# The second MLP matrix converted to bf16 beside the input projection of block 1, in 16 square pieces, in place of 8 pieces of whole rows beside the first MLP matrix

## The chip, the cores and the metric

One Trainium2 chip, all 8 cores. Each core computes two of the 16 sequences by itself; the cores exchange nothing. The time is the device time in microseconds (us) of the slowest core, lower is better.

## What is computed

One layer of a residual block on x (16, 2048, 1024) with a condition vector c. Cut to what matters here:

```
mod = silu(c) @ W_ada + b_ada          # shift1, scale1, gate1, shift2, scale2, gate2
h   = modulate(rms_norm(x), shift1, scale1)
P   = h @ w_in                         # 5552 columns: queries, keys, values, gates of two branches
y_a = gated linear attention (4 heads, chunked state recurrence) @ gla_w_o
y_b = latent attention (16 heads, q = .. @ w_uq, k,v = .. @ w_ukv, chunk-causal) @ mla_w_o
x   = x + gate1 * ((sigmoid(gA) * y_a + sigmoid(gB) * y_b) @ w_out)
h2  = modulate(rms_norm(x), shift2, scale2)
x   = x + gate2 * (relu(h2 @ mlp_w1)^2 @ mlp_w2)     # w1 1024x4096, w2 4096x1024
```

All inputs are float32. The kernel multiplies the weights in bf16.

## The kernel before

**Blocks and stages.** Each core goes through 8 blocks of 512 tokens (`BLOCKS`, n = 0 to 7). A block is a chain of stages: NS:0 (norm of x), T:0 (transposes), Wa (latent and value columns of the input projection), Wb (gate columns g, query and key columns of the linear attention), QG (latent up-projections, and the linear attention itself), A (attention), Mg (merge of the branches), WO (output projection), NS:1 and T:1 (second norm), F1 (first MLP matrix and the squared relu) and F2 (second MLP matrix). `plan()` lists groups of streams; `order()` interleaves the ticks of the streams in a group (`TICKS` says how many each has), and each engine's program issues its instructions in that one order. So A(1) runs beside F2(0), and QG(1) beside F1(0). Each engine's queue is in order; a stage that has no instruction on an engine takes no time there.

**The matrices in HBM.** TensorE can't use the float32 weights, so the kernel has a stream CV and some lines in RT that copy each matrix once, from float32 to bf16, from HBM to HBM (`win_s`, `wgo_s`, `w1_s`, `w2_s` and so on). These copies are DMAs that GpSimd issues (line L1536, helper `convert`). They run on DMA queue q0 ("software_dynamic"). CV:0 runs beside QG(0), CV:1 (w_out and w1) beside A(0), CV:2 (w2) beside QG(1) and F1(0). The profile's names cut digits away: `w_s<-mlp_w` is `w1_s<-mlp_w1` or `w2_s<-mlp_w2`, and `sb_slot<-w_s` is a load of either.

**Slots.** SyncE loads the bf16 weights from HBM to five buffers in SBUF, `slot0` to `slot4`, 512 KB each, used in turn (L402, queue q1, "hardware_dynamic"). A slot's next load is issued when TensorE has finished the product that last read it (`FREE_AT`), and in the fixed order of SyncE's program; its DMAs queue behind each other. From Wb(1) on that order is: two loads each for win_g half 0 and half 1, win_q 0, win_q 1, win_k (two), wukv, w1 0, w1 1, wuq 0, w1 2, w1 3, wuq 1, w1 4 and so on. In Wb a pair of 512-column loads feeds 32 matmuls; a load of 256 columns (win_q, w1) feeds 16. A load may start only when all copies of its matrix have landed:

```
sp.wait_ge(*at("cv_" + w, 0))
SP.dma_start(out=weights(n, w, i), in_=VIEW[w, i]).then_inc(*up("slot%d" % (k % NSLOT), (n, w, i), 16))
```

w2 is first loaded for F2(0), which comes after QG(1) and F1(0).

**Lines of TensorE in this part of the program.** L646 transposes the normed input, L653 are the products with win_m, win_v, win_g and win_k, L685 and L698 small steps, L659 the products with win_q and (from QG on) w1, L710 and L713 the cumulative sums beside win_k, L727, L730 and L733 the products with wukv that open QG, L745 those with wuq, L752 the transposes of q, L764, L775 and L782 the linear attention, L884 the products with w2 that open A(1) with F2(0). GpSimd's lines here: L1615 to L1628 rotary tables and the rotated key (in Wa), L1642 to L1646 the rotation of q (in QG), L1684 the square of the relu (F1), L1664 and L1673 merge and residual.

Of the kernel before, what the change touches and what calls it, by code (L numbers as in the profile page):

```python
# [44 lines left out]
def plan():  # L45

    g = [[[("RT", 0)]], [[("NS:0", 0)]], [[("T:0", 0)]], [[("Wa", 0)]], [[("Wb", 0)]],
         [[("QG", 0)], [("AD", 0)], [("CV:0", 0)]]]
    for n in range(LAST + 1):
        first = [[("A", n)]]  # L50
        if n > 0:
            first.append([("F2", n - 1)])
        else:
            first.append([("CV:1", 0)])
        if n < LAST:
            first.append([("NS:0", n + 1)])
        g.append(first)
        g.append([[("Mg", n)]])
        if n < LAST:
            g.append([[("T:0", n + 1)]])  # L60
        g.append([[("WO", n)]])
        if n < LAST:
            g.append([[("Wa", n + 1)], [("NS:1", n)]])
            g.append([[("T:1", n)]])
            g.append([[("Wb", n + 1)]])
            g.append([[("QG", n + 1)], [("F1", n)]] + ([[("CV:2", 0)]] if n == 0 else []))
        else:
            g += [[[("NS:1", n)]], [[("T:1", n)]], [[("F1", n)]], [[("F2", n)]]]
    return g


def order():

    seq = []
    for group in plan():
        at = []
        for k, stream in enumerate(group):
            keys = [(s, n) for s, n in stream for _ in range(ticks(s, n))]
            phase, length = PHASE.get(stream[0][0], (0.5, 0))
            at += [((i + phase) / (len(keys) + length), k, i, key) for i, key in enumerate(keys)]  # L80
        seq += [key for _, _, _, key in sorted(at)]
    return seq
# [20 lines left out]
class Table:  # L103
# [8 lines left out]
    def up(self, name, key, by=1):  # L112

        self.count[name] = self.count.get(name, 0) + by
        self.value[(name, key)] = self.count[name]
        return self.sem[name], by
# [53 lines left out]
def build(known=None):  # L170
# [4 lines left out]
    def din(name, shape, dt=F32):  # L175
        return nc.dram_tensor(name, list(shape), dt, kind="ExternalInput").ap()
# [23 lines left out]
    w2_d = din("mlp_w2", [DFF, D])  # L200
# [3 lines left out]
    def scr(name, shape, dt=BF16):  # L204
        return nc.dram_tensor(name, list(shape), dt, kind="Internal").ap()
# [6 lines left out]
    w2_s = scr("w2_s", [DFF, D])  # L212
# [9 lines left out]
    with ExitStack() as st:  # L222
# [1309 lines left out]
        def pool_program():  # L1532
            def convert(name, src, dst, rows, piece, c0=0, c1=None):
                c1 = c1 or src.shape[1]
                for r0 in range(0, rows, piece):
                    POOL.dma_start(out=dst[r0:r0 + piece, c0:c1], in_=src[r0:r0 + piece, c0:c1]).then_inc(*up("cv_" + name, 0, 16))  # L1536
# [20 lines left out]
            def CV(n, part):  # L1557
                if part == 0:
                    for k in range(2):
                        convert("win_ma", win_d[512 * k:512 * k + 512], win_s[512 * k:512 * k + 512], 512, 512, 3504, 4528)  # L1560
                        yield
                        convert("win_mb", win_d[512 * k:512 * k + 512], win_s[512 * k:512 * k + 512], 512, 512, 4528, 5552)
                        yield
                    for name, src, dst in (("wgo", wgo_d, wgo_s), ("wmo", wmo_d, wmo_s)):
                        for k in range(4):
                            convert(name, src[256 * k:256 * k + 256], dst[256 * k:256 * k + 256], 256, 256)
                            yield
                if part == 1:
                    for k in range(4):
                        convert("wout", wout_d[256 * k:256 * k + 256], wout_s[256 * k:256 * k + 256], 256, 256)  # L1570
                        yield
                    for k in range(8):
                        convert("w1", w1_d[128 * k:128 * k + 128], w1_s[128 * k:128 * k + 128], 128, 128)
                        yield
                if part == 2:
                    for k in range(8):
                        convert("w2", w2_d[512 * k:512 * k + 512], w2_s[512 * k:512 * k + 512], 512, 512)
                        yield
                    for k in range(4):
                        yield  # L1580
# [173 lines left out]
```

## Time and profile before

| | |
|---|---|
| median of 3 runs | 3231.57 us (3226.64 to 3463.89) |
| the profiled execution, its own time | 3232.63 us |
| its span, slowest core (core 0) | 3231.5 us |
| spans of the 8 cores | 3207.6 to 3231.5 us |
| TensorE (PE) busy | 2795.1 us, 86% |
| VectorE, ScalarE, GpSimd busy | 43%, 50%, 25% |
| DMA queue q0 (GpSimd's copies), share of 16 DMA engines | 12.2% of the span |
| DMA queue q1 (SyncE's loads and stores) | 47.4% of the span |

The span is 1.1 us shorter than the profiled execution's time, which is within 1.1 us of the median. PE is busy for most of the span from the eighth of its 40 slices on, except in one or two of them; the share of a queue is the time that its packets took, spread over 16 DMA engines. All rows below are of core 0.

### The profile page before, as it was taken

Reading aid. Unit: us, or ns where it says so; the run is one execution under the profiler, and the core shown is the slowest. Engines: PE = TensorE matmul, PEld = TensorE weight load, DVE = VectorE, ACT = ScalarE, POOL = GpSimd, SP = SyncE. Lnnn points to the kernel's source line nnn. Section 1 sums busy time; section 2 is a strip of 40 time slices with the busy share of each in tenths; the row PEclk is TensorE's granted clock in tenths of the full one; section 3 lists DMA queues with packets and bytes.
Section 4 is the critical chain, followed back from the end, with each engine's and each line's share of the span. In section 5 each row is a group of like instructions: output and inputs, shape, how many; then the busy total and the mean of one; then the engine's idle time right before and its main releaser. Section 6 shows DMA issues by size and latency. Waiting matters only on the chain.

```text
span 3231.5 us, 48732 instructions; the slowest of 8 cores (3207.6 to 3231.5 us)
## 1 busy us (share of the span) xinstructions
PE 2795.1 (86%) x13952; PEld 1281.7 (40%) x13952; DVE 1391.8 (43%) x2006; ACT 1627.5 (50%) x3437; POOL 796.3 (25%) x956
## 2 busy tenths in 40 slices
PE   2483738957999999999999999999999999999988
PEld 0131213423444444444444444444444444444443
DVE  1142421434734564354533643457345653544310
ACT  0221441445615785468944652576246853589530
POOL 1002101142131511251121513151216112410242
PEclk8696858978999999999999999999999999999999
DMA  8969896597464645465464646465546464554643
GB/s 133 178 166 136 183 135 156 133 155 164 138 179 135 158 147 177 149 155 143 138 185 126 171 140 202 132 163 146 175 124 162 138 181 141 140 140 131 179 125 130
DMA packets 615621, 491.75 MB, mean 152 GB/s; under 512 B 131316, under 2 KB 564836, under 8 KB 614632
## 3 DMA queue, kind: packets, MB, share of 16 engines
q1 hardware_dynamic: 584080, 412.20, 47.4%
q0 software_dynamic: 21536, 67.25, 12.2%
q10 hardware_dynamic: 9752, 9.20, 0.9%
q8 instruction: 127, 2.08, 0.3%
q14 instruction: 126, 1.03, 0.1%
HBM read 485.77 MB, written 74.32 MB: 173 GB/s over the span
## 4 chain that ended last, share of the span: by engine, by line
PE 67%; DMA 7%; DVE 6%; SPq 5%; POOL 5%; issue 4%; ACT 4%; another core or an unknown queue 1%; DVEq 0%; ACTq 0%; POOLq 0%
PE ps_b L659 23%; PE ps_b L884 13%; PE ps_b L835 7%; PE ps_b L820 7%; PE ps_b L653 6%; PE ps_b L862 3%; SPq L531 3%; DMA sb_actT<-w_ada 2%; PE ps_b L619 2%; DMA sb_slot<-win_s 2%; DVE sb_lat_tm L1466 2%; DMA sb_slot<-w_s 1%; DMA sb_R<-x 1%; POOL sb_actT L1684 1%
## 5 line engine op out<-in xcount | busy, mean ns | idle before, releaser
L659 PE MATMUL ps_b<-sb_hT,sb_slot 128*128 128x512 bf16 x3328 | 779.8, 384 | 98.9 <-DMA sb_slot<-w_s 48.8
L1139 ACT ACTIVATE sb_tmp<-ps_b,sb_rsk 128x512 bf16<-128x512 f32 (+3 forms) x1280 | 713.3, 622 | 182.8 <-PE ps_b L820 153.6
L884 PE MATMUL ps_b<-sb_slot,sb_actT 128*128 128x512 bf16 x2048 | 517.3, 380 | 21.8 <-DVE sb_tmp L1526 14.6
L659 PEld LDWEIGHTS ps_b<-sb_hT,sb_slot 128*128 128x128 bf16 x3328 | 316.3, 99 | 483.6 <-issue 145.2
L835 PE MATMUL ps_b<-sb_tmp,sb_big 128*128 128x512 bf16 (+3 forms) x1280 | 446.0, 355 | 33.9 <-DMA sb_big<-val_s 18.6
L820 PE MATMUL ps_b<-sb_qT,sb_big 100*128 100x512 bf16 (+3 forms) x1280 | 446.7, 355 | 14.8 <-ACT sb_tmp L1139 13.5
L1684 POOL TENSOR_TENSOR sb_actT<-sb_tmp 128x512 bf16<-128x512 f32 x256 | 265.2, 1039 | 671.3 <-ACT sb_tmp L1167 504.8
L653 PE MATMUL ps_b<-sb_slot,sb_hT 128*128 128x512 bf16 (+1 forms) x1536 | 336.2, 377 | 19.4 <-DMA sb_slot<-win_s 19.4
L1466 DVE RECIPROCAL sb_lat_tm<-sb_tmp 64x512 f32<-64x512 f32 x96 | 321.4, 3348 | 16.0 <-DVE sb_tmp L1458 15.4
L884 PEld LDWEIGHTS ps_b<-sb_slot,sb_actT 128*128 128x128 bf16 x2048 | 194.8, 97 | 237.2 <-issue 29.7
L1155 ACT ACTIVATE sb_tmp<-ps_b,sb_cols 128x512 f32<-128x512 f32 x128 | 87.3, 687 | 335.0 <-PE ps_b L659 334.9
L1496 DVE TENSOR_TENSOR sb_tmp<-ps_b,sb_tmp 128x512 f32<-128x512 f32 x128 | 88.1, 691 | 373.8 <-PE ps_b L659 358.6
L1697 POOL TENSOR_TENSOR sb_x<-sb_x,sb_tmp 128x512 f32<-128x512 f32 x64 | 83.1, 1311 | 658.6 <-DVE sb_tmp L1526 658.0
L1167 ACT ACTIVATE sb_tmp<-ps_b 128x512 f32<-128x512 f32 x256 | 151.0, 592 | 180.3 <-PE ps_b L659 160.9
L1458 DVE COPY sb_tmp<-ps_b 128x512 f32<-128x512 f32 x128 | 88.3, 690 | 345.5 <-PE ps_b L835 345.4
L653 PEld LDWEIGHTS ps_b<-sb_slot,sb_hT 128*128 128x128 bf16 x1536 | 150.9, 100 | 187.9 <-issue 27.2
L619 PE MATMUL ps_b<-sb_actT,sb_cact 128*2 128x512 f32 x192 | 98.6, 673 | 123.5 <-DMA sb_actT<-w_ada 120.7
L820 PEld LDWEIGHTS ps_b<-sb_qT,sb_big 100*128 100x128 bf16 x1280 | 126.0, 98 | 184.2 <-issue 76.3
L835 PEld LDWEIGHTS ps_b<-sb_tmp,sb_big 128*128 128x128 bf16 x1280 | 126.9, 99 | 179.6 <-issue 81.4
L1664 POOL TENSOR_TENSOR sb_R<-sb_tmp 128x512 bf16<-128x512 f32 x64 | 80.8, 1263 | 400.1 <-DVE sb_tmp L1496 400.1
L1406 DVE SCALAR_TENSOR_TENSOR sb_S<-sb_S,sb_dec,ps_b 128x256 f32<-128x256 f32 x248 | 102.6, 476 | 125.1 <-ACT sb_stat L1097 79.0
L1080 ACT ACTIVATE sb_Sbf<-sb_S 128x256 bf16<-128x256 f32 x256 | 100.3, 416 | 107.8 <-DVE sb_S L1397 53.7
(157 smaller groups left out, 2970.1 us busy)
## 6 DMA issues: line engine op xcount, KB each, us to landing
sb_slot<-w_s SPq DMA_DIRECT2D x256, 512.0 KB, 5.2
sb_slot<-win_s SPq DMA_DIRECT2D x160, 512.0 KB, 4.8
sb_big<-val_s SPq DMA_DIRECT2D x56, 512.0 KB, 4.7
sb_actT<-w_ada SPq DMA_DIRECT2D x12, 2048.0 KB, 17.0
sb_R<-x SPq DMA_DIRECT2D x32, 512.0 KB, 5.6
w_s<-mlp_w POOLq DMA_DIRECT2D x16, 1024.0 KB, 17.9
sb_slot<-wgo_s SPq DMA_DIRECT2D x32, 512.0 KB, 5.6
sb_slot<-wmo_s SPq DMA_DIRECT2D x32, 512.0 KB, 5.5
```

The costliest lines, as they stand in the source:

```text
L619: ins = PE.matmul(PB[i][0:2, :], lhsT=cact[:, kc, :], rhs=adaF[k][:, kc, :], start=(kc == 0), stop=(kc == 7))
L653: ins = PE.matmul(PB[i][:, 0:ncols], lhsT=hT[0][:, kc, tt * 128:(tt + 1) * 128], rhs=wv[kc // 4][:, kc % 4, 0:ncols], start=(kc == 0), sto ...
L659: ins = PE.matmul(PB[i][:, :], lhsT=wv[:, kc, c0:c0 + 128], rhs=src[:, kc, :], start=(kc == 0), stop=(kc == 7))
L820: ins = PE.matmul(PB[p][:, 0:w], lhsT=kbuf[g % 3][:, (k0 + kt) * 128:(k0 + kt + 1) * 128], rhs=qT[:, h, c0:TB], start=True, stop=True)
L835: ins = PE.matmul(PB[o][:, c0:TB], lhsT=vbuf[h // per % 2][:, NK * (h % per) + kt, :], rhs=pts[s % 4][:, 0:w], start=(kt == 0), stop=(kt = ...
L884: ins = PE.matmul(PB[acc[tt]][:, :], lhsT=actT[:, f, tt * 128:(tt + 1) * 128], rhs=wv[:, i, :], start=(f == 0), stop=(f == 31))
L1080: ACT.activation(out=Sbf[:, cc, h, :], in_=S[:, h, :], func=AF.Copy).then_inc(*up("g_a", (n, "sbf", tt, cc, h)))
L1139: ACT.activation(out=pts[s % 4][:, 0:w], in_=PB[where(("s", n, h, kt))][:, 0:w], func=AF.Exp, scale=rsk[:, kt, h:h + 1]).then_inc(*free((" ...
L1167: ACT.activation(out=tmp[:, 4 + f % 4, :], in_=PB[where(("ff", n, f))][:, :], func=AF.Relu).then_inc(*free(("ff", n, f)))
L1406: ins = DVE.scalar_tensor_tensor(out=S[:, h, :], in0=S[:, h, :], scalar=dec[:, tt, h, cc:cc + 1], in1=PB[where(("u", n, tt, cc, h // 2))][ ...
L1466: DVE.reciprocal(out=rden, in_=tmp[64:128, 2 + h % 2, :]).then_inc(*up("at_v", (n, "r", h)))
L1684: POOL.tensor_tensor(out=actT[:, f, :], in0=t, in1=t, op=ALU.mult).then_inc(*up("f1_p", (n, f)))
```

## The change

CV:2 moves one group ahead, from beside QG(1) and F1(0) to beside Wb(1). In that group TensorE, ScalarE and VectorE work and SyncE loads slots, while GpSimd has nothing to do. And w2 is no longer cut into 8 pieces of 512 whole rows (each contiguous in HBM on both sides) but into 16 pieces of 512 rows by 512 columns, two per tick of the stream: first the left half of all rows, then the right half. The bytes are the same.

```diff
@@ plan()
-            g.append([[("Wb", n + 1)]])
-            g.append([[("QG", n + 1)], [("F1", n)]] + ([[("CV:2", 0)]] if n == 0 else []))
+            g.append([[("Wb", n + 1)]] + ([[("CV:2", 0)]] if n == 0 else []))
+            g.append([[("QG", n + 1)], [("F1", n)]])
@@ CV, part 2
                     for k in range(8):
-                        convert("w2", w2_d[512 * k:512 * k + 512], w2_s[512 * k:512 * k + 512], 512, 512)
+                        for r in (2 * (k % 4), 2 * (k % 4) + 1):
+                            convert("w2", w2_d[512 * r:512 * r + 512], w2_s[512 * r:512 * r + 512], 512, 512, 512 * (k // 4), 512 * (k // 4) + 512)
                         yield
```

Only GpSimd's order changes; the orders of the other four engines are the same row for row. The lines of GpSimd's program below L1577 are one further down in the changed kernel.

GpSimd's queue, from the rotated key of Wa(1) (the last three rows of `sb_ktab`) to the first ticks of QG(1) with F1(0). Before, where 32x16384 is the form in which a copy of 512 contiguous rows is issued:

```order
L1626 TENSOR_TENSOR sb_tmp<-sb_tmp,sb_ktab 128x4x32
L1627 TENSOR_TENSOR sb_tmp<-sb_tmp,sb_ktab 128x4x16
L1628 TENSOR_TENSOR sb_tmp<-sb_tmp,sb_ktab 128x4x16
L1684 TENSOR_TENSOR sb_actT<-sb_tmp 128x512
L1536 DMA w2_s<-mlp_w2 32x16384
L1684 TENSOR_TENSOR sb_actT<-sb_tmp 128x512 x3
L1536 DMA w2_s<-mlp_w2 32x16384
L1642 TENSOR_TENSOR sb_tmp<-sb_big,sb_qtab 128x256
```

The same place now:

```order
L1627 TENSOR_TENSOR sb_tmp<-sb_tmp,sb_ktab 128x4x32
L1628 TENSOR_TENSOR sb_tmp<-sb_tmp,sb_ktab 128x4x16
L1629 TENSOR_TENSOR sb_tmp<-sb_tmp,sb_ktab 128x4x16
L1536 DMA w2_s<-mlp_w2 512x512 x16
L1685 TENSOR_TENSOR sb_actT<-sb_tmp 128x512 x4
L1643 TENSOR_TENSOR sb_tmp<-sb_big,sb_qtab 128x256
```

All 16 copies now stand in a row directly behind the rotated key, with no instruction between them, and none is left among the squares.

GpSimd's queue in the second half of QG(1) with F1(0), before:

```order
L1536 DMA w2_s<-mlp_w2 32x16384
L1684 TENSOR_TENSOR sb_actT<-sb_tmp 128x512 x3
L1536 DMA w2_s<-mlp_w2 32x16384
L1684 TENSOR_TENSOR sb_actT<-sb_tmp 128x512 x2
L1536 DMA w2_s<-mlp_w2 32x16384
L1684 TENSOR_TENSOR sb_actT<-sb_tmp 128x512 x3
L1536 DMA w2_s<-mlp_w2 32x16384
L1684 TENSOR_TENSOR sb_actT<-sb_tmp 128x512 x12
```

The same place now:

```order
L1643 TENSOR_TENSOR sb_tmp<-sb_big,sb_qtab 128x256
L1644 TENSOR_TENSOR sb_tmp<-sb_big,sb_qtab 128x8x16
L1645 TENSOR_TENSOR sb_tmp<-sb_big,sb_qtab 128x8x16
L1647 TENSOR_TENSOR sb_big<-sb_tmp 128x8x32
L1685 TENSOR_TENSOR sb_actT<-sb_tmp 128x512 x21
```

The squares of F1(0) follow each other without a copy between them.

## Rows read from the trace of the kernel before

**Rows 1.** TensorE in order of time, block 1: start, length, line, count, idle before:

```profile
570.51 19.82 PE L653 MATMUL ps_b<-sb_slot,sb_hT 128*128 128x432 bf16 x96
597.08 13.99 PE L653 MATMUL ps_b<-sb_slot,sb_hT 128*128 128x512 bf16 x64
611.96 7.08 PE L659 MATMUL ps_b<-sb_hT,sb_slot 128*128 128x512 bf16 x32
618.88 1.02 PE L710 MATMUL ps_b<-sb_tmp,sb_cst 128*128 128x512 f32 x2
632.44 0.59 PE L727 MATMUL ps_b<-sb_latT,sb_slot 128*128 128x512 bf16 x2
...
778.65 1.02 PE L884 MATMUL ps_b<-sb_slot,sb_actT 128*128 128x512 bf16 x4 [0.41 <-issue]
```

**Rows 2.** The same view, QG(2) with F1(1): its first row, two of F1, the next stage:

```profile
1028.51 0.59 PE L727 MATMUL ps_b<-sb_latT,sb_slot 128*128 128x512 bf16 x2
...
1035.89 1.89 PE L659 MATMUL ps_b<-sb_hT,sb_slot 128*128 128x512 bf16 x8
...
1041.94 1.89 PE L659 MATMUL ps_b<-sb_hT,sb_slot 128*128 128x512 bf16 x8
...
1116.89 1.02 PE L884 MATMUL ps_b<-sb_slot,sb_actT 128*128 128x512 bf16 x4 [1.68 <-DVE sb_ogT L1426]
```

**Rows 3.** The same view, TensorE's waits in QG(1) with F1(0):

```profile
701.04 3.57 PE L659 MATMUL ps_b<-sb_hT,sb_slot 128*128 128x512 bf16 x8 [21.94 <-DMA sb_slot<-w_s]
...
715.87 3.42 PE L659 MATMUL ps_b<-sb_hT,sb_slot 128*128 128x512 bf16 x8 [3.59 <-DMA sb_slot<-w_s]
...
719.78 1.90 PE L659 MATMUL ps_b<-sb_hT,sb_slot 128*128 128x512 bf16 x8
...
749.03 3.57 PE L659 MATMUL ps_b<-sb_hT,sb_slot 128*128 128x512 bf16 x8 [22.60 <-DMA sb_slot<-w_s]
```

**Rows 4.** DMA queues, QG(1) with F1(0), 632 to 779 us: packets, MB, share:

```profile
q1 hardware_dynamic: 35245, 15.19, 47.4%
q0 software_dynamic: 384, 8.39, 42.6%
...
sb_slot<-w_s SPq DMA_DIRECT2D x19, 512.0 KB, 9.6
```

**Rows 5.** DMA queues, QG(2) with F1(1), 1028.5 to 1117 us:

```profile
q1 hardware_dynamic: 34568, 14.56, 69.2%
...
sb_slot<-w_s SPq DMA_DIRECT2D x18, 512.0 KB, 6.2
```

**Rows 6.** DMA queues, end of Wa(1) and Wb(1), 581 to 632 us:

```profile
q1 hardware_dynamic: 6972, 5.27, 35.5%
...
sb_slot<-win_s SPq DMA_DIRECT2D x7, 512.0 KB, 4.8
```

**Rows 7.** GpSimd in order of time, from the rotated key to F1(0):

```profile
580.73 0.31 POOL L1628 TENSOR_TENSOR sb_tmp<-sb_tmp,sb_ktab 128x64 f32<-128x64 f32 x1
636.64 1.04 POOL L1684 TENSOR_TENSOR sb_actT<-sb_tmp 128x512 bf16<-128x512 f32 x1 [55.59 <-PE ps_b L730]
```

**Rows 8.** GpSimd in order of time, copies of the input matrix at the start:

```profile
45.78 4.89 POOL L1536 DMA_DIRECT2D win_s<-w_in  x8
```

**Rows 9.** DMA queues, 110 to 124 us, 512-column copies:

```profile
q0 software_dynamic: 1375, 1.31, 94.0%
q1 hardware_dynamic: 111, 0.38, 11.6%
```

**Rows 10.** DMA queues, 104 to 110 us, 512-column copies beside loads:

```profile
q1 hardware_dynamic: 305, 0.89, 56.7%
q0 software_dynamic: 307, 0.31, 49.8%
```

**Rows 11.** DMA queues, 450 to 480 us, w1's whole-row copies beside a load:

```profile
q0 software_dynamic: 152, 3.28, 98.8%
q1 hardware_dynamic: 151, 0.08, 1.7%
```

**Rows 12.** Busy time by stretch: PE, PEld, DVE, ACT, POOL, clock, DMA share, GB/s:

```profile
581.00:632.00 51.00, 48.71 (x262) 26.06 (x260) 16.36 (x34) 28.82 (x62) 0.04 (x1) 0.97 0.36 105
632.00:779.00 147.00, 90.08 (x477) 41.18 (x476) 56.20 (x117) 57.59 (x150) 53.67 (x72) 0.80 0.93 168
```

## The prediction

> **What bounds the kernel now.** The table of engines puts PE at 86% of the span, so I looked first for the stages in which it isn't busy, and whose clock is low. The busy time by stretch shows one near the change: from 632 to 779 us PE works 90 of 147 us at a mean granted clock of 0.80, with the DMA engines at 0.93 [rows 12]. TensorE in order of time gives the stage's ends: QG(1) with F1(0) starts at 632.44 and the next stage at 778.65, 146.2 us [rows 1]. The same work one block later, where nothing is converted, goes from 1028.51 to 1116.89, 88.4 us [rows 2]. So conversion beside QG(1) costs **57.8 us**, and this is all the change can win back at its old place. Its form is seen in the waits: TensorE stands 21.9, 3.6 and 22.6 us for a slot load [rows 3], whose median landing is 9.6 us against 6.2 in the quiet block [rows 4, 5]. After such a wait eight matmuls take 3.4 to 3.6 us in place of 1.90 [rows 3], that is, at 1.2 GHz for a while, not 2.4.
>
> The reason is the manner in which the two queues share the DMA engines. Where 1 KB pieces of q0 run beside q1, both moved the same number of packets, 307 and 305 [rows 10]; where q0 has pieces of 32 KB, again 152 and 151, but q1 moved 0.08 MB in 30 us [rows 11]. The engines take turns, a piece each. A load of 512-byte packets has 1024 of them, 64 on each of 16 engines, so beside big pieces it stands still until the copy is through.
>
> **What the change takes away.** All eight copies leave QG(1). With them go q0's 42.6% of 147 us, 62.6 us of 16 engines, for 8.39 MB [rows 4], and eight issues on GpSimd, which no one was waiting for. I take the stage to fall to block 2's 88.4 us, less whatever still hangs over from Wb: **-57.8 us**. What is late next in it are GpSimd's rotations and VectorE's evictions, as in block 2, and they are in the 88.4.
>
> **When the copies run now.** GpSimd ends the rotated key at 581.0 and its next work is the first square at 636.6, for which it stood idle 55.6 us [rows 7]. The 16 copies wait for nothing. Eight copies were issued in 4.9 us [rows 8], so 16 take some 10 us, to about 591, beside nothing. GpSimd's cover is 55.6 us, so its own part costs nothing. But from 582 q0 is full, and the copies are no longer spread over QG: they meet Wa's last loads and all of Wb's.
>
> **What the copies cost in DMA time.** No trace shows w2 in square pieces. A square copy is 512 rows of 1 KB out, so 16 copies are 8192 pieces, 512 on each engine. Nearest is the copy of 512 columns of w_in: 94.0% of 14 us for 1375 packets is 14 x 0.94 x 16 / 1375 = **153 ns** a piece [rows 9]; beside loads it was 6 x 0.498 x 16 / 307 = 156 ns [rows 10]. The same bytes in whole rows took 62.6 x 16 / 8192 = **122 ns** per KB [rows 4], the low end. I take 153, because it is the same operation with the same size of piece; both ends go into the range. That makes 512 x 0.153 = 78 us of all 16 engines, against 62.6 before: squares save no DMA time, they make each turn short.
>
> **What lies beside it.** From 581 to 632 q1 uses 35.5% of 51 us with 6972 packets, 42 ns each [rows 6]. Free DMA time in that stretch is about 33 us; the copies need 78. So they don't fit, and they share by turns. I walk through the loads with a turn of 153 + 42 = 195 ns: a load with 512 columns (32 pieces an engine) takes 6.2 us, one with 256 columns (win_q, w1; 64 pieces) 12.5 us, wuq 3.4, wukv 2.4, each in the queue's order, and lands 2.5 us after its last piece (the quiet 4.8 us [rows 6] less 1.3 to 2.7 us of service at 42 ns). A load starts once its slot is free, by the times of [rows 1], shifted by the delay collected so far:
>
> - win_g half 0 and the first of half 1, issued 583.5: served by 589.7 and 596.0. They are needed from 597.1: no wait.
> - second of win_g half 1 and win_q 0, issued 590.3: served by 602.2 and 614.7, landed 604.7 and 617.2. win_q 0 is needed at 612.6: **4.6 us** (with 0.6 for win_g, 5.2 in all).
> - win_q 1 and the first win_k, issued 604.1: landed 629.7 and 635.9. win_q 1 was wanted 3.5 us into L659, at 620.7: 9.0 us more, 14.2.
> - second win_k, issued 611.7: landed 642.1, wanted at 618.9 + 14.2 = 633.1: 9.0 more, **23.2 us** at the end of Wb; QG(1) starts at 655.6.
> - wukv and w1 0, landed 644.5 and 657: just in time.
> - w1 1: served by 667, landed 669.5. It is needed 7.4 us into QG [rows 2], at 663.1: 6.4 more, 29.6.
> - wuq 0, landed 672.9, in time. w1 2, behind it, landed 685.4, needed 13.4 us into QG [rows 2], at 675.5: 9.9 more, **39.5 us**.
> - By then q1 has had 504 turns: 504 x 0.042 + 78 = 99 us after 582 is 681 to 683, so the copies are through, before the stores of v (L526, L531) have begun, and the rest runs as in block 2.
>
> The first four waits leave a slower clock behind (3.4 us for eight matmuls after 3.6 us of standing [rows 3]), but the next load is late anyway and hides it; after the last one it costs 1.6 us. Sum: 39.5 + 1.6 = **+41 us**. The same walk at 122 ns (a turn of 164) gives 24 us at the same point, with all copies through at about 665.
>
> **Sum.** -57.8 + 41 = -17 us: 3232.6 - 17 = 3215.6 by the profiled execution's time, and 3214.6 from the median, which lies 1.1 us below it: **3215 us**, -0.5%. With the low price it is 3198.
>
> **Rivals.**
>
> *Copies nearly hidden.* Short pieces may slip between the loads: SyncE's loads are in bursts, the DMA engines are at 0.36 in the new place [rows 12], and the median 512 KB load needs only a few us. If the copies take less than 122 ns, or a load gets more than every second turn, the wait falls to between 0 and 22 us: 3174 to 3197 us. Against it stands the count: 78 or even 62.6 us don't fit into 33 free ones, and packets were equal in number in both stretches where the two queues met. That is also the ceiling: a gain over 57.8 us, 1.8%, has no source.
>
> *The wait changes its place whole.* The walk hides slow matmuls behind the next late load. If each of five waits keeps its 1.6 us, and ScalarE's stores of k (q10) take turns as a third queue in QG, 10 to 15 us come on top of 41: 3226 to 3240, no difference.
>
> *Square pieces are dear: slower than before.* The walk's wait grows by (41 - 24) / 31 = 0.55 us for each ns that a piece costs, so it reaches 57.8 us at a piece of **184 ns**. The 153 ns are from w_in, whose rows lie 22,208 bytes apart; w2's lie 4096 bytes apart on one side and 2048 on the other, for all 16 engines of all 8 cores at once. Beyond 184 ns the copies also outlast the point at which v is stored in packets of 128 bytes, each of which then takes a whole turn (34568 packets of q1 pass in a QG stage [rows 5]). At 230 ns the wait is 57.8 + 25: 3257 us. For it speaks that rows this regular are not in the trace in square pieces; against it that whole rows of the same matrix ran at 122 ns, so its place in memory is not bad in itself.
>
> The Trainium skill, "DMA: Bandwidth & Descriptors", section "Latency and other measured facts", has a rule against such a layout: copies between HBM tensors whose row pitch is a large power of two lost half their rate at 4 MiB (103 against 207 GB/s). Its smallest pitch is 512 KiB; no row here bears on it yet. If the rule held at 4 KiB, a piece would cost twice the row's 153 ns, and by the walk's slope the wait would be over 100 us, an estimate of about 3290 us. I give that result 0.03 of the 0.12 below.
>
> *The change doesn't do what it says:* excluded by GpSimd's order; the copies are the first thing behind the rotated key.
>
> **How the numbers follow.** Forecast, a gain of 8 to 36 us: 0.52, 3196 to 3224. Nearly hidden, down to 3174: 0.20. Changed place, up to 3240: 0.16. Dear pieces, 3240 and more: 0.12. The range leaves out most of the last and the edge of the second: 3185 to 3240. A measurement of this kernel tells about 2% (65 us) from no change. Faster by over 2% would need more than the 57.8 us: 0.01. Slower by over 2% needs pieces near twice the price: 0.03. Within 2%: 0.96.
>
> **What the profile of the changed kernel should show.** Sixteen copies issued between 581 and about 591. q0 busy from 582 to some 680, with 8192 pieces at about 153 ns. TensorE waiting for win_q and win_k in Wb(1), some 23 us together, where before it waited for nothing, and for w1 1 and w1 2 early in QG(1), some 16 us. Slot loads in Wb landing in 9 to 30 us. No wait over 15 us. The stage after QG(1) starting near 762 us in place of 778.65 on core 0, and all later stages as before. I am wrong if the piece is not near 153 ns, if turns are not one for one, or if something outside 581 to 779 moves.

## The result and the profile after

The changed kernel took **3218.1 us** (median of 8 runs, 3205.48 to 3586.51), the kernel before 3231.8 us (8 runs on the same chips, 3225.2 to 3578.86). The ratio is **0.995, 95% interval 0.9931 to 0.9969**: a gain of 16 us, 10 to 22. That is less than 2%, and clear of the noise. A program on all 8 cores has executions in which one die runs at a lower clock and some per cent longer; ratios leave those out, medians and ranges don't, and of the last profile below only the undisturbed die, cores 4 to 7, is used.

The slowest core is now core 1 (span 3215.4 us), so its rows are shown. TensorE in order of time, from Wa(1) on; columns as in [rows 1] and [rows 3], which these answer:

```profile
565.97 19.82 PE L653 MATMUL ps_b<-sb_slot,sb_hT 128*128 128x432 bf16 x96
...
600.29 9.01 PE L653 MATMUL ps_b<-sb_slot,sb_hT 128*128 128x512 bf16 x32 [8.79 <-DMA sb_slot<-win_s]
614.79 8.59 PE L653 MATMUL ps_b<-sb_slot,sb_hT 128*128 128x512 bf16 x32 [5.49 <-DMA sb_slot<-win_s]
...
635.23 5.16 PE L659 MATMUL ps_b<-sb_hT,sb_slot 128*128 128x512 bf16 x16 [7.32 <-DMA sb_slot<-win_s]
649.35 2.04 PE L710 MATMUL ps_b<-sb_tmp,sb_cst 128*128 128x512 f32 x2 [8.96 <-DMA sb_slot<-win_s]
...
665.97 0.59 PE L727 MATMUL ps_b<-sb_latT,sb_slot 128*128 128x512 bf16 x2
...
682.40 3.57 PE L659 MATMUL ps_b<-sb_hT,sb_slot 128*128 128x512 bf16 x8 [8.34 <-DMA sb_slot<-w_s]
...
690.83 1.89 PE L659 MATMUL ps_b<-sb_hT,sb_slot 128*128 128x512 bf16 x8 [1.02 <-DMA sb_slot<-w_s]
...
762.62 1.02 PE L884 MATMUL ps_b<-sb_slot,sb_actT 128*128 128x512 bf16 x4 [0.41 <-issue]
```

The reader is to see three things. Wa(1) and Wb(1), where TensorE waited for no load before, now have four waits, 30.6 us together. QG(1) with F1(0) has two, where it had three larger ones on core 0, and takes 762.62 - 665.97 = 96.7 us in place of core 0's 146.2. And behind each longer wait the matmuls are slower: 32 of them in 9.0 and 8.6 us against 7.0 in [rows 1], that is partly at 1.2 GHz.

GpSimd in order of time, which answers [rows 7] and [rows 8]: sixteen copies in 10.4 us, and then it stands idle.

```profile
576.46 10.38 POOL L1536 DMA_DIRECT2D w_s<-mlp_w  x16
672.34 1.04 POOL L1685 TENSOR_TENSOR sb_actT<-sb_tmp 128x512 bf16<-128x512 f32 x1 [85.50 <-ACT sb_tmp L1167]
```

The DMA queues while the copies run, 579 to 689 us, which answers [rows 4] and [rows 6]:

```profile
q0 software_dynamic: 8441, 8.38, 69.6%
q1 hardware_dynamic: 8224, 6.15, 26.8%
...
sb_slot<-win_s SPq DMA_DIRECT2D x7, 512.0 KB, 26.1
sb_slot<-w_s SPq DMA_DIRECT2D x4, 512.0 KB, 30.3
```

One packet of q1 for each of q0 over 110 us, as in [rows 10]. The 8192 pieces cost 0.696 x 110 x 16 / 8192 = 150 ns each. A slot load lands in 26 us, where it took 4.8.

One core's span also holds whatever its first 550 us did; so all versions below are compared by stage, from the first instruction of one stage to the first of the next in TensorE's order of time, as the mean of the cores. "Stall" is the sum over what the same stages take with no part of w2 copied beside them: Wa to QG 149.8 us (block 2), A(1) 108.5 and Mg(0) 95 (both in the kernel before; they are counted where a version copies w2 there).

The 95 us of Mg(0) are not a quiet stage: the whole-row copies of w1 still run at its start, in every version. In the kernel before, core 0, it goes from 461.5 to 556.7 us, 95.2, and Mg(1), with nothing converted beside it, from 887.2 to 952.6, 65.4. The difference is mainly one wait:

```profile
498.90 3.57 PE L659 MATMUL ps_b<-sb_hT,sb_slot 128*128 128x512 bf16 x8 [33.81 <-DMA sb_slot<-win_s]
```

So "stall" counts w2's share alone, and some 30 us of w1's stay in all rows of the table.

| w2 copied as, beside | Mg(0) | Wa, Wb(1) | QG(1) | A(1) | stall | ratio, 95% interval |
|---|---|---|---|---|---|---|
| rows, QG (before) | 95.4 | 60.6 | 147.5 | 108.5 | 58 | 1 |
| squares, Wb (the change) | 95.1 | 100.5 | 91.9 | 108.5 | 43 | 0.995, 0.9931 to 0.9969 |
| squares, QG | 93.3 | 61.0 | 147.0 | 108.5 | 58 | 1.0003, 0.9979 to 1.0027 |
| rows, Wb | 93.2 | 125.8 | 87.3 | 108.0 | 63 | 1.0016, 0.9981 to 1.0052 |
| squares, 8 Wb + 8 QG | 94.5 | 82.2 | 116.2 | 109.7 | 49 | 0.9982, 0.9951 to 1.0013 |
| squares, 6 Mg + 4 Wb + 6 QG | 107.1 | 65.6 | 104.2 | 110.3 | 32 | 0.9943, 0.9913 to 0.9972 |
| squares, 8 Wb + 8 A(1) | 95.3 | 81.9 | 87.3 | 127.7 | 39 | 0.9946, 0.9926 to 0.9965 |
| squares, 4 Mg + 4 Wb + 8 A(1) | 96.1 | 68.5 | 87.3 | 129.3 | 28 | 0.9913, 0.9892 to 0.9933 |
| the same, paced in A(1) | 95.9 | 65.6 | 87.4 | 129.4 | 25 | 0.9912, 0.9882 to 0.9941 |
| squares, 4 Mg + 4 Wb + 3 QG + 5 A(1) | 96.2 | 66.4 | 88.4 | 116.1 | 14 | 0.9886, 0.9854 to 0.9917 |
| squares, 4 Mg + 4 Wb + 5 QG + 3 A(1) | 94.9 | 65.4 | 95.8 | 109.6 | 12 | 0.9871, 0.9841 to 0.9901 |
| 2 KB pieces, Wb | 92.9 | 119.4 | 87.4 | 108.9 | 57 | one run |
| 512-byte pieces, Wb | 93.7 | 76.0 | 118.5 | 108.1 | 45 | one run |

The runs were made on several chips and at several times, so ratios to the kernel before, run beside each, are compared, not medians.

### The profile page after: what moved, and what is told of

Read it like the earlier page. It is cut to its first block, busy times and chain, and to the rows that moved or that the text cites. A ratio compares the mean times of both kernels' runs of the same rounds, so it can differ in the third digit from the quotient of the medians.

```text
span 3215.4 us, 48740 instructions; the slowest of 8 cores (3179.7 to 3215.4 us)
## 1 busy us (share of the span) xinstructions
PE 2796.8 (87%) x13952; PEld 1281.3 (40%) x13952; DVE 1392.6 (43%) x2006; ACT 1631.0 (51%) x3437; POOL 802.3 (25%) x964
## 4 chain that ended last, share of the span: by engine, by line
PE 67%; DMA 9%; DVE 6%; POOL 6%; issue 4%; ACT 3%; SPq 2%; another core or an unknown queue 1%; DVEq 0%; ACTq 0%; POOLq 0%
PE ps_b L659 24%; PE ps_b L884 13%; PE ps_b L820 7%; PE ps_b L835 7%; PE ps_b L653 6%; DMA sb_slot<-win_s 3%; PE ps_b L862 3%; PE ps_b L619 2%; DVE sb_lat_tm L1466 2%; DMA sb_R<-x 1%; DMA sb_slot<-w_s 1%; DMA sb_actT<-w_ada 1%; SPq L531 1%; POOL sb_actT L1685 1%; POOL sb_tmp L1643 1%
## 5 line engine op out<-in xcount | busy, mean ns | idle before, releaser
L1080 ACT ACTIVATE sb_Sbf<-sb_S 128x256 bf16<-128x256 f32 x256 | 100.5, 417 | 107.3 <-DVE sb_S L1406 52.7
```

What stands on the lines that cost most here:

```text
L1080: ACT.activation(out=Sbf[:, cc, h, :], in_=S[:, h, :], func=AF.Copy).then_inc(*up("g_a", (n, "sbf", tt, cc, h)))
```

## The experiments

### The shape alone and the place alone

Squares at the old place. Against the kernel before:

```diff
                     for k in range(8):
-                        convert("w2", w2_d[512 * k:512 * k + 512], w2_s[512 * k:512 * k + 512], 512, 512)
+                        for r in (2 * (k % 4), 2 * (k % 4) + 1):
+                            convert("w2", w2_d[512 * r:512 * r + 512], w2_s[512 * r:512 * r + 512], 512, 512, 512 * (k // 4), 512 * (k // 4) + 512)
                         yield
```

> The shape alone: 16 square pieces, but at the old place, beside QG(1) and F1(0), two per tick. The theory of turns (each waiting queue moves one packet per turn, so a busy copy queue slows every load and store by the number of its packets, and the packets of QG, 512 and 128 bytes, are the smallest) expects a stall of 55 to 75 us in QG(1) with F1(0), where whole rows cost 57.8: 3229 to 3249 us, no gain from the shape alone. The rival, that short pieces let the loads slip through, expects the stall to fall under 30 us: 3190 to 3205 us.

Measured: 3223.7 us against 3219.7, ratio 1.0003 (0.9979 to 1.0027); stall 58 us, as before the change. TensorE's waits in QG(1), which on core 0 of the kernel before stood in three large rows, lie in nine of 0.5 to 11 us on core 3 (on other cores single ones reach 18); one of them:

```profile
732.02 3.26 PE L659 MATMUL ps_b<-sb_hT,sb_slot 128*128 128x512 bf16 x8 [10.74 <-DMA sb_slot<-w_s]
```

Their sum on that core is 52.5 us. The rival falls: short pieces alone win nothing. The stall is at the low end of what the theory of turns expected, and one of its premises doesn't hold. A turn is a packet for a packet only with the loads. While v is stored in packets of 128 bytes, q1 moves over three of them for each piece of q0, and q0 isn't short of work (114 pieces per us, against 77 while the changed kernel's copies run). Core 3, 660 to 665 us:

```profile
q0 software_dynamic: 570, 0.56, 70.9%
q1 hardware_dynamic: 1925, 0.24, 33.0%
```

Whole rows at the new place:

```diff
-            g.append([[("Wb", n + 1)]])
-            g.append([[("QG", n + 1)], [("F1", n)]] + ([[("CV:2", 0)]] if n == 0 else []))
+            g.append([[("Wb", n + 1)]] + ([[("CV:2", 0)]] if n == 0 else []))
+            g.append([[("QG", n + 1)], [("F1", n)]])
```

> The place alone: 8 copies of whole rows, beside Wb(1). The theory of turns expects that loads stand still while 32 KB pieces are queued: GpSimd issues all eight at once, they take 8 x 7.8 = 63 us, the load of win_g issued behind them lands at their end, so TensorE has one wait of 45 to 55 us in Wb(1) and a quiet QG(1): 3222 to 3230 us, worse than the squares at the same place (3218). The rival, that only the DMA time of the copies counts (62.6 us for whole rows against 77 for squares), expects it to be about 14 us better than the squares: 3200 to 3208 us.

Measured: 3231.2 us against 3219.7, ratio 1.0016 (0.9981 to 1.0052), stall 63 us. TensorE in order of time (core 3), and the queues from 570 to 640 us:

```profile
648.74 15.68 PE L653 MATMUL ps_b<-sb_slot,sb_hT 128*128 128x512 bf16 x64 [64.17 <-DMA sb_slot<-win_s]
```

```profile
q0 software_dynamic: 348, 7.80, 99.0%
q1 hardware_dynamic: 316, 0.32, 2.8%
```

Again a packet for a packet, and with q0's of 32 KB the loads get 0.32 MB in 70 us. One wait of 64 us, longer than the 45 to 55 expected, holds the whole stall, and QG(1) is as quiet as in block 2. The rival, that only the copies' DMA time counts, expected 3200 to 3208 us, and falls. So **neither part of the change gains by itself; only both together do**. That the stage needs small pieces, or it stands still, is shown. That small pieces need a stage whose own loads have large packets (1 KB for most loads of Wb, 512 bytes in QG) fits the runs, but is argued: the two stages differ in more than their packets.

### The size of a piece

The changed kernel with 16 copies of every second row, whole (2 KB pieces), and with 32 copies of 256 columns (512-byte pieces):

```diff
                     for k in range(8):
-                        for r in (2 * (k % 4), 2 * (k % 4) + 1):
-                            convert("w2", w2_d[512 * r:512 * r + 512], w2_s[512 * r:512 * r + 512], 512, 512, 512 * (k // 4), 512 * (k // 4) + 512)
+                        for p in range(2):
+                            every = [a[512 * k:512 * k + 512].rearrange("(r two) n -> two r n", two=2)[p] for a in (w2_d, w2_s)]
+                            convert("w2", every[0], every[1], 256, 256, 0, 1024)
```

```diff
                         for r in (2 * (k % 4), 2 * (k % 4) + 1):
-                            convert("w2", w2_d[512 * r:512 * r + 512], w2_s[512 * r:512 * r + 512], 512, 512, 512 * (k // 4), 512 * (k // 4) + 512)
+                            for c0 in (512 * (k // 4), 512 * (k // 4) + 256):
+                                convert("w2", w2_d[512 * r:512 * r + 512], w2_s[512 * r:512 * r + 512], 512, 512, c0, c0 + 256)
```

> The changed kernel with another shape alone: 16 copies of every second row, whole, so pieces of 2 KB in place of 1 KB, at the same place. The theory of turns: fewer turns for the loads while the copies run (256 an engine in place of 512), so a longer stall, between the squares' 42.6 us and the whole rows' 63: 46 to 54 us of Wa(1) to QG(1) over block 2's length. If only the copies' DMA time counted, it would be 3 to 10 us shorter than with squares.

> The changed kernel with another shape alone: 32 copies of 512 rows by 256 columns, pieces of 512 bytes. If a piece's price falls with its bytes (77 ns), the loads get 1024 turns for the same copy time, and the stall falls slightly below the squares' 42.6 us, to 33 to 42. If a piece has a floor near 98 ns (the copies' least at 1 KB), the copies take 100 us or more of all engines and the stall rises to 55 to 75 us. I expect the second, since the copies of packets of 128 bytes at the start took far more per byte.

The queues while the copies run, 2 KB pieces (core 6, 566 to 654 us):

```profile
q0 software_dynamic: 4348, 8.39, 78.2%
q1 hardware_dynamic: 5220, 4.17, 21.8%
```

and 512-byte pieces (core 7, 570 to 688 us):

```profile
q0 software_dynamic: 16889, 8.39, 63.1%
q1 hardware_dynamic: 15014, 8.40, 34.1%
```

The price goes by bytes: 0.782 x 88 x 16 / 4096 = 269 ns for 2 KB, 150 for 1 KB, 0.631 x 118 x 16 / 16384 = 73 ns for 512 bytes. With 2 KB pieces the loads get 4.17 MB through while the copies run, with 1 KB 6.15, with 512 bytes 8.40. The stall is 57 us with 2 KB, somewhat over the 46 to 54 expected, though the copies are through sooner.

With 512 bytes I was wrong: I expected a floor under the price of a piece and 55 to 75 us, and it is 45 us, no better and no worse than squares by one run (the branch with the price by bytes had expected 33 to 42). Wa and Wb are 24 us shorter than with squares, QG is 27 us longer. But QG's part is another wait, which neither branch had: this version has 32 copies in a row in place of 16, and GpSimd stands before the last one. GpSimd, ScalarE and TensorE, core 7:

```profile
567.65 19.77 POOL L1536 DMA_DIRECT2D w_s<-mlp_w  x31
683.94 0.61 POOL L1536 DMA_DIRECT2D w_s<-mlp_w  x1 [96.53 <-issue]
```

```profile
685.71 0.60 ACT L1167 ACTIVATE sb_tmp<-ps_b 128x512 f32<-128x512 f32 x1 [26.91 <-POOL sb_actT L1686]
```

```profile
686.45 3.57 PE L659 MATMUL ps_b<-sb_hT,sb_slot 128*128 128x512 bf16 x8 [24.88 <-ACT sb_tmp L1167]
```

The squares of F1 stand behind that copy in GpSimd's queue, ScalarE waits for them, and TensorE for ScalarE. All 8 cores show it: GpSimd stands 88 to 97 us, TensorE 13 to 27 us for it (21 on the mean), and for loads in QG under 4 us. So this run doesn't tell what 512-byte pieces would cost the loads without that stand; for Wa and Wb they were the better piece. Why GpSimd stands before the thirty-second copy is not shown; with 16 copies it doesn't.

### How much of the stall is the place, how much the number of copies

Eight squares beside Wb(1), eight in QG(1) with F1(0). In this and the versions below `convert` is called with the same 512 by 512 pieces; the list of parts says which pieces a stream issues, first and last, and further down also in how many ticks:

```diff
-            g.append([[("Wb", n + 1)]] + ([[("CV:2", 0)]] if n == 0 else []))
-            g.append([[("QG", n + 1)], [("F1", n)]])
+            g.append([[("Wb", n + 1)]] + ([[("CV:2", 0)]] if n == 0 else []))
+            g.append([[("QG", n + 1)], [("F1", n)]] + ([[("CV:3", 0)]] if n == 0 else []))
...
+                    first, last = {2: (0, 8), 3: (8, 16)}[part]
```

> The same 16 square pieces, 8 beside Wb(1) and 8 spread over QG(1) with F1(0). The theory of turns: 256 turns an engine in Wb(1) cost 22 to 27 us, 256 in QG(1), whose own packets are smaller and come faster, 25 to 38 us; together more than the 47 us that all of them cost in Wb(1): 3218 to 3232 us. The rival, that what doesn't fit into the free DMA time of the stretch is what waits (78 us of copies, 33 us free in Wb, 24 in QG), expects about 20 to 25 us of stall: 3193 to 3200 us.

Measured: ratio 0.9982 (0.9951 to 1.0013), stall 49 us, 21 in Wb and 28 in QG. That is 2.6 us for each copy in Wb and 3.5 in QG, but QG's 28 us hold a wait of another kind, at the first row of the next stage (core 5; 9 to 12 us on all cores):

```profile
754.49 1.87 PE L884 MATMUL ps_b<-sb_slot,sb_actT 128*128 128x512 bf16 x4 [11.98 <-DMA sb_slot<-w_s]
```

It is the first load of w2, which waits until all of w2 is copied, and the copies were spread to the very end of QG. Without it a copy in QG costs some 2.2 us, no more than in Wb. What counts is not the free DMA time either: by that rival 20 to 25 us would have been left, and without the late load it is still 38.

Six beside Mg(0), four beside Wb(1), six in QG(1):

```diff
-        g.append([[("Mg", n)]])
+        g.append([[("Mg", n)]] + ([[("CV:4", 0)]] if n == 0 else []))
...
+                    first, last = {4: (0, 6), 2: (6, 10), 3: (10, 16)}[part]
```

> The same 16 square pieces spread one at a time over a longer stretch: 6 beside Mg(0), 4 beside Wb(1), 6 beside QG(1) with F1(0). If free DMA time is what counts there is more than enough (36 us in Mg and WO, 33 in Wb, 24 in QG) and the stall falls under 15 us: 3180 to 3190 us. The theory of turns expects that the loads of Mg (512-byte packets, one load per 3.5 us of TensorE) suffer as those of QG do, 20 to 26 us in Mg, 10 to 12 in Wb, 15 to 27 in QG, less what the slots in advance hide of each single copy: 3212 to 3232 us.

Measured: ratio 0.9943 (0.9913 to 0.9972), stall 32 us: 12 in Mg, 4 in Wb, 16 in QG. It lies between the two expectations (under 15; 45 to 65 less what the slots hide). The four copies in Wb cost 1.1 us each, where eight cost 2.6 each and sixteen 2.5. Of QG's 16 us some 10 are again the first load of w2, late because the copies were spread to the very end (core 2):

```profile
730.06 1.87 PE L884 MATMUL ps_b<-sb_slot,sb_actT 128*128 128x512 bf16 x4 [10.31 <-DMA sb_slot<-w_s]
```

### The right half of w2 later

F2(0) reads the left 512 columns in its first half, the right ones in its second. With a semaphore of its own the right half can be copied beside A(1):

```diff
-                sp.wait_ge(*at("cv_" + w, 0))
+                sp.wait_ge(*at("cv_w2r" if w == "w2" and i >= 8 else "cv_" + w, 0))
...
+        if n == 1:
+            first.append([("CV:3", 0)])
...
+                    first, last, width = {4: (0, 4, 12), 2: (4, 8, 12), 3: (8, 16, 4)}[part]
```

> Square pieces of the left half 4 beside Mg(0) and 4 beside Wb(1); the right half, which F2(0) needs only for its second half, with a semaphore of its own beside the first third of A(1). Theory of turns: about 8 us in Mg, 5 in Wb, and 5 to 15 in A(1), where the loads are few; the whole stall is 18 to 28 us, 30 to 40 us less than before, ratio 0.987 to 0.991. The rival: A(1) turns dear, because each head waits for loads of keys and values that take turns with the copies; over 30 us there, and no gain over the changed kernel, ratio 0.995 or more.

> The left half (8 square pieces) beside Wb(1), the right half (8) with a semaphore of its own beside the first third of A(1). Wb should cost 21 us as with half and half, QG(1) with F1(0) under 2; A(1) 5 to 15 by the theory of turns, over 30 by its rival. Whole stall 26 to 38 us, ratio 0.990 to 0.994; by the rival 0.998 or more.

(The third number of the list is the ticks. In the second version the list is {2: (0, 8, 12), 3: (8, 16, 4)}, nothing beside Mg.)

Measured: 0.9913 (0.9892 to 0.9933), stall 28 us, and 0.9946 (0.9926 to 0.9965), 39 us. Stalls and ratios lie at the edge of what was expected or just outside (28 us and 0.991, 38 us and 0.994); A(1) costs 19 to 21 us, more than the 5 to 15 of the theory. Four copies beside Mg, 14 us apart, cost 1 us, where six, 7 to 27 us apart, cost 12; all of them are issued behind the wait for w1's copies.

The next version paces the copies of A(1), against the first of these two (and gives them five ticks in place of four):

```diff
+                            if i > 8:
+                                pool.wait_ge(*full(("O", 1, min(i - 9, 4))))
```

> The version with 4 beside Mg(0), 4 beside Wb(1) and 8 beside A(1), with one thing changed: GpSimd issues the last seven copies only as TensorE ends heads 0 to 4 of A(1), in place of all at once. If pacing hides copies, A(1) costs 8 to 14 us in place of 20.8; ratio 0.987 to 0.990. If the sum of turns is all that counts, A(1) stays at 18 to 22 us, ratio 0.990 to 0.993.

Measured: ratio 0.9912 (0.9882 to 0.9941), A(1) 129.4 us as before. Pacing, which spread the issue of eight copies from 15 over 34 us, changes nothing in A(1). By its expectation this spoke for the sum of turns. SyncE's queue in order of time (core 4) and TensorE's wait show another cause, which pacing leaves as it is too:

```profile
737.47 29.87 SPq L404 DMA_DIRECT2D sb_slot<-w_s  x2
```

```profile
772.34 0.58 PE L822 MATMUL ps_b<-sb_qT,sb_big 100*128 100x512 bf16 x1 [17.12 <-DMA sb_big<-key_s]
```

Between two loads of w2 SyncE stands for some 30 us: it runs ahead of TensorE, comes to the first load of the right half, and waits for its copies. The load of keys behind it in the same queue comes too late. With pacing this one wait, 17 to 22 us by core, is the whole cost of A(1). Without pacing only part is of this kind (12.5 us on core 2); before it TensorE waits for a load of values that SyncE had issued before it stood, and that took 22.1 us to land beside the copies:

```profile
735.95 1.46 SPq L514 DMA_DIRECT2D sb_big<-val_s  x1
```

```profile
758.20 0.59 PE L837 MATMUL ps_b<-sb_tmp,sb_big 128*128 128x512 bf16 x1 [8.48 <-DMA sb_big<-val_s]
```

This gave the last two versions, which copy fewer pieces beside A(1):

```diff
+            g.append([[("QG", n + 1)], [("F1", n)]] + ([[("CV:5", 0)]] if n == 0 else []))
...
+                    first, last, width = {4: (0, 4, 12), 2: (4, 8, 12), 5: (8, 11, 12), 3: (11, 16, 5)}[part]
```

> Square pieces over four places: 4 beside Mg(0), 4 beside Wb(1), 3 in QG(1) with F1(0), 5 (right half, semaphore of its own) beside the first part of A(1). If single copies far apart are hidden by the slots loaded ahead, and what costs is a row of copies queued at once, A(1) falls from 20.8 to about 10 us, QG costs 3 to 6, Mg and Wb 1 and 8 as in the version with three places: 22 to 26 us of stall in place of 28, ratio 0.988 to 0.992. If the sum of turns is all that counts, it is the same 28 to 31 us, ratio 0.990 to 0.994.

Measured: 3183.0 us against 3226.8, ratio 0.9886 (0.9854 to 0.9917), stall 14 us: A(1) 8, Wa and Wb 5, Mg 1, QG none. The stall is below both of its expectations (22 to 26 and 28 to 31 us), the ratio inside the first. Then {4: (0, 4, 12), 2: (4, 8, 12), 5: (8, 13, 12), 3: (13, 16, 3)}:

> As the version over four places, but 5 square pieces in QG(1) with F1(0) and only 3 beside A(1), in place of 3 and 5. In A(1) the traces of the last versions show SyncE standing at its wait for the right half of w2 (19 us with 5 copies, 30 to 32 with 8), with a load of keys behind it in its queue for which TensorE then waits. If that wait is the cost of A(1), three copies land before SyncE comes to it: A(1) falls from 116 to 108 to 111 us, QG rises by 2 to 8 us; whole stall 9 to 16 us, ratio 0.986 to 0.989. If A(1) cost by turns, it stays near 113 us, and QG's rise makes this no better: 0.989 to 0.991.

Measured: ratio **0.9871 (0.9841 to 0.9901)**, stall 12 us. A(1) is 109.6 us, 1 over the quiet one, and SyncE's stand is gone (core 5):

```profile
741.97 7.57 SPq L404 DMA_DIRECT2D sb_slot<-w_s  x2
749.59 0.59 SPq L501 DMA_DIRECT2D sb_big<-key_s  x1
```

QG rose by 7 us in exchange. The forecast from SyncE's wait held (108 to 111 us, against 113 by turns), and the traces show the chain from that wait to the load of keys to TensorE; the number of copies fell with it, so their turns are not taken apart from it in this last step. Between these two versions nothing is decided, their intervals overlap. Both beat the kernel before by 1.1 to 1.3% and the changed one by 0.6 to 0.8% by the ratios.

## Why the prediction was right, and where its terms were off

**The total.** Forecast 3215 us and a gain of 17 us; measured 3218.1 and 16 us. By the stages the two profiles differ by 208.1 - 192.4 = 15.7 us in Wa(1) to QG(1) on the mean of the cores; the mean of their spans differs by 17.8. Its two terms, what QG loses and what the copies cost the loads, are both confirmed in size. That the second came out at 43 against 41 is in part luck: its two halves missed by 17 and 15 us in opposite directions (below).

**What QG loses.** Right. Its copies cost 57.8 us on core 0 by the difference to block 2, and 58 on the mean of the cores; all of that left, and block 2's length was the right floor (87.3 with nothing hanging over, in the version with whole rows in Wb).

**GpSimd's part.** Right: issued in 10.4 us against 10, hidden by 85.5 us of idle time.

**The price of a piece.** 153 ns forecast, 150 measured. The layout of w2 (rows 4096 bytes apart) costs nothing against that of w_in, so the rival of the dear pieces falls. The Trainium skill's rule on row pitch ("DMA: Bandwidth & Descriptors", section "Latency and other measured facts") was measured from 512 KiB on; carried over to 4 KiB it would have given twice the price. The trace shows no loss there, 150 ns against 153. (By the walk's slope twice the price is 41 + 0.55 x 153 = 125 us of wait and 3300 us; the prediction has 3290.) The copies ran 110 us, forecast 101, mostly because q1's packets beside them were dearer than the 42 ns I took: 0.268 x 110 x 16 / 8224 = 57 ns.

**Turns.** Right for the loads: packets in equal numbers, 504 turns forecast, 8224 / 16 = 514 counted. The versions with whole rows and with 2 KB confirm it: fewer turns, a longer stall. Wrong for the stores of v, where the prediction lets each packet of 128 bytes take a whole turn: 1925 of them passed beside 570 pieces in the version with squares at the old place. The forecast sum doesn't use that, as it has the copies through before the stores; the rival of the dear pieces did.

**How the wait splits.** Here the walk missed. It put 23.2 us into Wa and Wb and 16.3 + 1.6 into QG; the mean of the cores is 39.9 and 3.3. Two terms of it were too small, and a third too large.

First, the landing. I took 2.5 us beyond a load's own turns, from quiet loads. The first load of win_g was issued at 579.0 and landed 21.1 us later, where I had 8.7, so TensorE waited 8.8 us for a load that I had in time. The queues from 580 to 584 us show why it began late: q1 moved nothing, though its loads were issued.

```profile
q0 software_dynamic: 372, 0.37, 108.6%
```

From 590 to 600 us turns are even again:

```profile
q0 software_dynamic: 748, 0.74, 72.8%
q1 hardware_dynamic: 740, 0.73, 33.3%
```

Each load behind then starts later by that much. It isn't GpSimd's issuing that holds q1 off. In the version with six, four and six pieces GpSimd had issued its four in Wb by 585.9 us (core 0), SyncE issued two loads from 585.9 on, and from 586 to 589.5 us q1 still moved nothing:

```profile
q0 software_dynamic: 597, 0.60, 115.7%
...
sb_slot<-win_s SPq DMA_DIRECT2D x2, 512.0 KB, 15.3
```

What it is stays open.

Second, the clock. "The next load is late anyway and hides it" is the step that failed: on core 1 the 32, 32 and 16 matmuls and the first step of win_k's stage took 9.0, 8.6, 5.2 and 6.4 us in place of 7.0, 7.0, 3.6 and 3.4. From 577 to 666 us the mean granted clock was 0.83, where it was 1.00 on that core before (575 to 625 us). That is 8.2 us, none of it hidden: waits of 30.6 and 8.2 us make 38.8 of the 39.6 us by which Wa(1) and Wb(1) are longer on that core. A likely reason is that a slower product also frees its slot later, so that the next load starts later; no run takes this apart.

Third, QG: it began 15 us later than forecast, with fewer copies left, so only 9.4 us of waits were left for it. The turns still to come were the same ones, met earlier. That the sum held for this reason (43.2 us against 41, set by the copies' whole time and by how many turns the loads get meanwhile, not by where a wait lands) is argued; no run tells it from misses that happened to cancel.

**The forecast for a single wait** (none over 15 us) held: 9.0 at most on core 1, 12.1 on any core.

## What to carry to other kernels

Where two DMA queues share the engines packet for packet, a background copy costs by its packets' size against those of the loads that it meets: cut the copy into pieces about as short as the loads' own, and put it beside a stage whose loads have large packets; either alone gained nothing here. Shorter pieces mustn't mean many more copies in a row on the issuing engine: with 32 of them GpSimd itself stood. Few copies are hidden by the buffers loaded ahead (four cost 1 to 7 us, eight in a row 21), so spread them over stages, but not up to the moment at which the first reader waits for all of them (some 10 us here). The best versions give each half of what is copied a semaphore of its own, which no run tests by itself; the wait for it belongs late in the queue of the engine that loads, since everything behind that wait stands too.

The section on the kernel before says that TensorE can't use the float32 weights. It is this kernel's choice, which multiplies its weights in bf16: L710 in [rows 1] is a product in float32.

## What the runs showed that I had not expected

- A copy's price per byte hardly depends on its piece: 0.13 to 0.15 ns per byte and engine for 512-byte, 1 KB and 2 KB pieces (73, 150, 269 ns).
- A wait of 4 to 9 us for a load is enough to bring the granted clock down for most of the 16 or 32 matmuls that follow (5.2 us for 16 in place of 3.6).
- The same eight copies beside A(1) cost 21 us, whether issued in 15 us or over 34; paced, all of it by one wait in SyncE's queue.
- 128-byte stores pass a copy's pieces at more than three to one, where loads of 512 bytes and 1 KB go one to one.
- GpSimd, which had issued 16 copies in 10.4 us, stood 88 to 97 us before the last of 32.
- The largest stall that conversion leaves is now w1's, some 30 us in Mg(0), which no version here touches.
